# Moving the product of convolution and sigmoid in the first projections from GpSimd to VectorE, two tiles an instruction

**Profile.** How to read it: one execution, slowest core, us unless ns; L and a number is a source line. 1 busy time by engine, 2 the same in 40 slices (tenths; PEclk the granted TensorE clock), 3 DMA queues, 4 the chain that set the end, 5 groups by cost and what they waited for, 6 DMA issues and landing times.

```text
span 1277.8 us, 21731 instructions
## 1 busy us (share of the span) xinstructions
PE 1203.2 (94%) x9104; PEld 1036.6 (81%) x9104; DVE 672.2 (53%) x1175; ACT 502.9 (39%) x809; POOL 70.4 (6%) x65
## 2 busy tenths in 40 slices
PE   7999689999999989999999999898999899999996
PEld 6998579998879979999978789666999656667665
DVE  6775775587776465654555332674555541121223
ACT  5674423634374454553443221557433200101012
POOL 2531112000000000000000000000001000000000
PEclk9998989999999989999998999999999799999999
DMA  9545030243414646544564221302558779999990
GB/s 363 196 150 230 1 132 1 102 165 130 165 67 150 247 165 231 192 177 165 193 230 157 108 99 67 132 1 81 220 195 328 298 316 419 420 420 419 420 384 34
DMA packets 36207, 254.63 MB, mean 199 GB/s; under 512 B 4048, under 2 KB 4192, under 8 KB 5904
## 3 DMA queue, kind: packets, MB, share of 16 engines
q1 hardware_dynamic: 33552, 237.83, 48.1%
q0 software_dynamic: 2560, 15.42, 3.1%
HBM read 252.19 MB, written 1.05 MB: 198 GB/s over the span
## 4 chain that ended last, share of the span: by engine, by line
PE 85%; DVE 10%; ACT 2%; issue 2%; DMA 0%; DVEq 0%; ACTq 0%
PE bank L1210 14%; PE bank L662 12%; PE bank L656 12%; PE bank L657 12%; PE bank L618 9%; PE bank L996 5%; PE bank L1045 4%; PE bank L1003 2%; PE bank L694 2%; PE bank L1228 1%; PE bank L767 1%; DVE ring_low L1851 1%; PE bank L782 1%; PE bank L675 1%; DVE stat L2319 1%
## 5 line engine op out<-in xcount | busy, mean ns | idle before, releaser
L1851 DVE TENSOR_TENSOR ring_low<-ring,w_high 128x2048 fp32r<-128x2048 f32 x104 | 237.9, 2290 | 170.1 <-ACT w_high L1405 169.9
L1405 ACT ACTIVATE w_high<-ring 128x2048 fp32r<-128x2048 f32 x104 | 199.5, 1918 | 313.0 <-PE bank L662 220.4
L656 PE MATMUL bank<-nT_high,w_high 128*128 128x256 f32 (+1 forms) x448 | 114.4, 295 | 0.0
L656 PEld LDWEIGHTS bank<-nT_high,w_high 128*128 128x128 f32 x448 | 84.2, 188 | 2.6 <-issue 2.4
L1210 PE MATMUL bank<-more,xs 128*64 128x256 f32 x704 | 84.3, 379 | 1.4 <-DVE xs L2496 1.4
L656 PE MATMUL bank<-hcl,w_high 128*128 128x256 f32 (+1 forms) x288 | 82.9, 319 | 2.2 <-DVE hcl L2295 2.2
L657 PE MATMUL bank<-hcl,w_high 128*128 128x256 f32 (+1 forms) x288 | 80.6, 310 | 0.0
L1210 PEld LDWEIGHTS bank<-more,xs 128*64 128x64 f32 x704 | 54.7, 137 | 27.3 <-issue 2.3
L656 PE MATMUL bank<-nMs,w_high 128*128 128x256 f32 x256 | 65.2, 292 | 2.0 <-DVE nMs L2240 2.0
L657 PE MATMUL bank<-nMs,w_high 128*128 128x256 f32 x256 | 64.9, 291 | 0.0
L657 PE MATMUL bank<-nT_low,w_high 128*128 128x256 f32 (+1 forms) x272 | 64.7, 280 | 0.0
(11 more groups left out here) (533 smaller groups left out, 2508.5 us busy)
## 6 DMA issues: line engine op xcount, KB each, us to landing
ring<-stream SPq DMA_DIRECT2D x167, 1024.0 KB, 4.9
more<-stream SPq DMA_DIRECT2D x56, 1024.0 KB, 16.3
more<-stream POOLq DMA_DIRECT2D x10, 1024.0 KB, 14.7
c<-constants_one SPq DMA_DIRECT2D x1, 1653.0 KB, 16.1
qc<-h_in SPq DMA_DIRECT2D x4, 272.0 KB, 4.0
c<-constants_two POOLq DMA_DIRECT2D x1, 1056.0 KB, 9.7
beside<-stream POOLq DMA_DIRECT2D x1, 1024.0 KB, 13.1
hT<-h_in POOLq DMA_DIRECT2D x1, 1024.0 KB, 5.7
```

Of the source, the lines that this page charges most:

```text
L656: nc.tensor.matmul(into[j], w, high_x(k), start=first, stop=False, skip_group_check=True)
L1405: A(w_high[:, d % 2, :], ring[:, s, :], ACT.Copy).then_inc(high_ready, 1)
L1851: TT(ring_low[:, s, :], ring[:, s, :], w_high[:, d % 2, :], sub).then_inc(low_ready, 1)
```

**Old kernel.**

| | before |
|---|---|
| time, median of 3 | 1279.03 us (1278.43 to 1281.69) |
| profiled execution, its own time | 1279.59 us |
| its span | 1277.8 us |
| PE busy | 1203.2 us (94%) |
| DVE busy | 672.2 us (53%) |
| ACT busy | 502.9 us (39%) |
| POOL busy | 70.4 us (6%) |
| granted TensorE clock, mean | 0.974 |

**Computes.**

```python
def _causal_conv(x, w):
    K = w.shape[0]
    T = x.shape[1]
    xp = jnp.pad(x, ((0, 0), (K - 1, 0), (0, 0)))
    y = xp[:, 0:T] * w[0]
    for j in range(1, K):
        y = y + xp[:, j:j + T] * w[j]
    return y
...
    qkv = jax.nn.silu(_causal_conv(jnp.concatenate([q, k, v], axis=-1), conv_w))
    q, k, v = jnp.split(qkv, [GDN_QK_W, 2 * GDN_QK_W], axis=-1)
...
    q = _l2norm(q) * (GDN_DK ** -0.5)
    k = _l2norm(k)
```

**Modification.** The loop of 24 products on GpSimd goes. VectorE gets a function `gate_pair(u)`, which multiplies the two tiles of unit `u` by the two halves of `scr` in one instruction of 128 x 544 elements and counts `conv_ready` up by two. It is called for unit `u - 1` when the taps of both tiles of unit `u` are issued, ahead of `lows`; for the last unit once more after the loop. ScalarE's code isn't touched.

```diff
-            for t in range(24):
-                pool.wait_ge(sig_ready, t + 2)
-                nc.gpsimd.tensor_tensor(conv_dst(t), conv_dst(t), scr[:, t % 2, 0:T], mul).then_inc(conv_ready, 1)
...
+            def gate_pair(u):
+
+                kind, j = CONV_TILES[2 * u]
+                pair = {"gk": kc, "gv": vc, "gq": qc}[kind][:, j:j + 2, :]
+                dve.wait_ge(sig_ready, 2 * u + 3)
+                TT(pair, pair, scr[:, :, 0:T], mul).then_inc(conv_ready, 2)
+
             for t in range(24):
                 kind, j = CONV_TILES[t]
                 bank = full(dve, (kind, j))
...
                 if t % 2 == 1:
+                    if t > 1:
+                        gate_pair(t // 2 - 1)
                     lows(min(t // 2 + 2, CONV_SPLIT))
+            gate_pair(CONV_UNITS - 1)
```

**Effect.** The kernel now needs 1.3% more time.

The changed kernel took 1297.80 us in the median of 8 executions (1292.74 to 1315.33), the kernel before 1278.83 us (1278.15 to 1281.69). The ratio is 1.0134, 95% interval 1.0119 to 1.0150: slower by 1.3%, about 17 us. The profiled execution took 1293.46 us (before: 1279.59), its span is 1291.6 us (before: 1277.8). So the two traces, both at a mean clock of 0.974, are 13.8 us apart.

A forecast was written before the change was run, and what follows sets the result against it. The prediction took a closed loop of waits in the projections, 8.5 us a unit, 1.6 over TensorE's pitch, to bound the kernel; with the late norm scaling, TensorE goes on 18 us later, giving 1297 us, range 1289 to 1302.

The forecast's parts named there:

- closed loop of waits: Projections, once per unit: taps 3.04, product 0.80, sigmoid about 0.35, high copy 1.91, low 2.29, hops about 0.1; 8.5 us.
- the first copy in the loop: ScalarE's high copy in the projections: first 2.3 us late, last, eight loops of 1.6 on, 15.1 us late.
- end the projections: TensorE ends the projections 13 us late, after the last high copy comes 15.1 us late.
- about 2 us of slack: TensorE in the projections has about 2 us of slack before it needs a high copy.
- VectorE's scaling by the norms: End of the stage: last two gate_pairs stand ahead; scaling can start at about 116.5 instead of 97.38, 19.1 us later.
- the work behind `tri_ready`: After the norm scaling: TensorE goes on 18 us later, into VectorE and ScalarE chains that give nothing back.
- the 1.0 us of slack: At `tri_ready`, before the change: the copy giving it ends at 113.82, 1.0 us before TensorE wants it at 114.82.
- The way to the other side: Projections: high copies run far enough ahead, other fillers absorb the end; 1278 us, no change; 0.04 within 0.3%.

**Why the prediction was right.**

The forecast was 1297 us (1289 to 1302), slower with 0.94; the median came to 1297.8 us. The direction, the mechanism and the stage are confirmed, but the closeness of the number is partly luck: the mechanism was put at 18 us, the traces show 14, and what brings the median close to the forecast all the same is an extra that the forecast had no term for.

**The main cause: a closed loop of waits, 8.24 us a unit where TensorE needs 6.9.** A unit is two tiles of the projections. Its first sigmoid reuses a half of the buffer `scr`, so it waits for the product of the unit before; that product was put on VectorE behind all six taps (the multiply-adds of the convolution) of the current unit; the rounded copy of a later unit's weights, the high copy, stands behind that sigmoid on ScalarE, VectorE's subtraction that makes the low part of the weights behind the copy, the next taps behind the subtraction. The forecast saw this loop in the code and added it up from single rows to 8.5 us. It was 8.24 in every unit: the product took 0.72 us and not 0.80 (which was the norm scaling, slowed by GpSimd), and the rows follow each other closer than their lengths say. With the product moved ahead of the taps, all 12 still on VectorE, the distance from one subtraction to the next was 6.85 us and the kernel took 1280.9 us; with ScalarE's copy put ahead of the sigmoid instead, 1281.1 us; the kernel before beside them, 1280.3 us. With only the wait for both tiles' taps added to the kernel before, and the products still on GpSimd, the distance was 7.55 us and the kernel took 1288.1 us. So it is the order of the waits, not the amount of work, which is 12 x 0.72 = 8.6 us and fits into VectorE's idle time.

**The sum over the loop.** The forecast let the first copy in the loop come 2.3 us late and each of eight turns add 1.6. The first was 2.3 us late (31.57 against 29.31), the last 14.5 us (97.51 against 82.98; forecast 15.1). Two errors nearly cancel in this: a turn took 8.24 us and not 8.5, but the same copies stood only 6.71 us apart on average before, not 6.9, since the first two distances were 6.08 and 6.21. TensorE was forecast to end the projections 13 us late and was 11.45 late. The forecast gave it about 2 us of slack before it needs a copy, without a row for it; before the change it took up the last copy 3.25 us after its end, and after the change 0.10 us. On the way there it waits for something that the forecast didn't name: in eight units, for 0.94 to 1.25 us, the squares for the norms, which stand behind the high copy and the second sigmoid on ScalarE and so are late with the loop.

**The end of the stage.** The forecast had VectorE's scaling by the norms 19.1 us late and TensorE 18 us late at the work behind `tri_ready`, the signal at the end of this scaling and some small steps. The scaling was 18.4 late (115.78 against 97.38), TensorE 14.3, of which 13.8 are left at the end of the program. This is the term that was mis-sized: it carried the delay of the scaling over unshortened. But the eight scaling instructions take 5.0 us after the change (115.78 to 120.80) and took 7.3 before (97.38 to 104.67), and behind them VectorE had waited 0.85 us for TensorE, which now is long done. With the 1.0 us of slack that the forecast counted, 18.4 becomes 14.3. The part of it that is beyond TensorE's own 11.45 us exists only because ScalarE's roots are late with the loop: with the loop opened by the product ahead of the taps, and the last two products still ahead of the scaling, TensorE came to this point with no delay of its own.

**From 14 us to 17.** At a mean clock of 0.974 both kernels' traces are 13.8 us apart; by the ratio the change costs 17 us. A second profiled execution of the changed kernel, at 1297.8 us, had a mean clock of 0.969, and 0.58 instead of 1.00 from 12 to 20 us, ahead of the stage; it was 2.8 us later than the first at the end of the stage for it. The forecast had no term for this. That it explains all of the 3 us isn't shown: at an equal clock of 0.974 the changed kernel's spans still differ by 3.1 us.

**The way to the other side**, that the loop is hidden by high copies that run ahead, didn't come: each copy is held by the loop itself, from the second unit on.

**What to carry to other kernels.**

When work moves to an engine with enough idle time, don't compare busy time with idle time; write down, for one turn of the steady loop, who waits for whom, and look for a closed ring through the in-order queues. Here 0.72 us of work a unit, in the wrong place, made a ring of 8.24 us against 6.9, and the same instruction a few lines higher cost nothing. The edge that closed it was the reuse of a small scratch buffer of two halves, and what paid for it was whatever stood behind the waiting instruction in its queue, here the weights' copy.

**What the runs showed of the hardware.**

VectorE and GpSimd slow each other on operands in SBUF. GpSimd's product of 128x272 took 0.78 us alone and 2.56 us when it met a low subtraction. In the kernel before, VectorE's subtraction runs from 64.33 to 66.62 us, and GpSimd's timeline has:

```profile
62.56 0.78 POOL L1345 TENSOR_TENSOR qc<-qc,scr 128x272 f32<-128x272 f32 x1 [2.22 <-ACT scr L1445]
64.69 2.56 POOL L1345 TENSOR_TENSOR qc<-qc,scr 128x272 f32<-128x272 f32 x1 [1.36 <-ACT scr L1445]
```

The second ends at 67.25, 0.63 us after the subtraction. The other direction shows in the norm scaling: four products took 3.19 us and the next four 4.18 us while GpSimd worked from 98.61 to 103.52, and 2.62 and 2.49 us with GpSimd empty. There both lost: GpSimd's four products took 1.21 to 1.37 us each. With the wait added to the kernel before, one product of GpSimd, from 110.97 us on, met the last three of the same eight instructions; it took 2.23 us, and VectorE lost nothing (2.62 and 2.49 us). So who loses differs. The Trainium skill, page "SBUF — State Buffer", section "SBUF: two separate sides", says that VectorE operations with two inputs in SBUF and GpSimd operations that read SBUF share a pair of ports as an exclusive lock, held for a whole instruction by whoever starts first. The rows above agree: the subtraction starts first, at 64.33, and the GpSimd product of 64.69 waits it out.

Taking GpSimd out of the stage was thus a gain for VectorE, 2.3 us in the norm scaling. In the two kernels with the loop opened it brought nothing measurable: what it gave was used up by the last two products, which stand ahead of the scaling.
